# Two attentions in one long kernel: mask, bias and sink added by TensorE, softmax read from PSUM, rows scaled by GpSimd

## The diff under test

TensorE now writes bias and mask into the score banks as a product of the identity with the bias table (float32 in the neighbourhood attention, float32r in the other one), and accumulates the scores on top. The sinks enter as a 257th column of the scores, by one more product with the identity for each head. VectorE takes the maximum from PSUM, ScalarE takes the exponential from PSUM and writes the probabilities to SBUF, and GpSimd multiplies them with the reciprocal. The copies of the outputs, and in the neighbourhood attention those of the transposed values too, move from ScalarE to VectorE. The probabilities have four buffers instead of three; transposes and value products come one step later. The sliding-window attention has two output banks and one more warming product. The mask and the identity are copied to float32r before the query projection is evacuated. The loop of GpSimd over the slabs is split around the attentions.

```diff
--- before
+++ after
@@ -238,8 +242,15 @@
             return ybuf[:, k, 1:T + 1]
         sinks = cst[:, NCST - 16:NCST]
-        p_buf = yflat[:, 1536:3072].rearrange("p (b h k) -> p b h k", b=3, h=2)
-        pt_buf = yflat[:, 3072:4096].rearrange("p (b h a k) -> p b h a k", b=2, h=2, a=2)
+        p1_buf = yflat[:, 0:2056].rearrange("p (b h k) -> p b h k", b=4, h=2)
+        pt1_buf = yflat[:, 2056:3080].rearrange("p (b h a k) -> p b h a k", b=2, h=2, a=2)
+        na_bias = work[:, 12:24, :].rearrange("p k t -> p (k t)").rearrange("p (h k) -> p h k", h=8)
+        swa_mask = work[:, 18, :]
+        mask_r, ident_r = hid_hi[:, 0, :].rearrange("p (b k) -> p b k", b=2), hid_hi[:, 1, 0:128]
+        NEG_MAX, SUM, MAX, RECIP = 12, 16, 20, 24
+        def tiny(at, t, count=2):
+            return small[:, at + 2 * (t % count):at + 2 * (t % count) + 2]
         vb_buf = scratch[:, 2, :].rearrange("p (b k) -> p b k", b=2)
         vt_buf = scratch[:, 3, :].rearrange("p (b a k) -> p b a k", b=2, a=2)
...
+            def softmax(steps, recip, done):
+                for t in range(steps):
+                    pool.wait_ge(recip, t + 1)
+                    for h in range(2):
+                        p = p1_buf[:, t % 4, h, 0:256]
+                        inst = nc.gpsimd.tensor_scalar(p, p, tiny(RECIP, t, 4)[:, h:h + 1], None, ALU.mult)
+                    inst.then_inc(done, 1)
             lo(0, 0)
-            done = 1
+            split(1, FIRST["conv_branch"] + 1)
+            softmax(STEPS[0], S["at_recip"], S["at_p"])
+            done = FIRST["conv_branch"] + 1
             for name, n in POST_NO.items():
...
                     rwkv_pool()
                     done = FIRST["rwkv_o"] + 1
+                if name == "mixer1_post":
+                    split(done, FIRST["o2"] + 1)
+                    softmax(STEPS[1], S["sw_recip"], S["sw_p"])
@@ -638,24 +664,21 @@
                         post_slabs(f"ffn{f}_post", first + kt, hid_hi, hid_lo, kt=kt,
                                    eager=lambda: eager_out(key, first + kt, kt))
-            def attention(a, q_of, k_of, v_of):
-                g0, steps = 16 * a, STEPS[a]
-                for t in range(steps + 3):
-                    if a == 1 and t == 2:
-                        pe.wait_ge(banks_free[1], FIRST["o2"] // 2)
+            def attention_0():
+                steps = STEPS[0]
+                for t in range(steps + 4):
                     if t < steps:
                         if t >= 2:
-                            pe.wait_ge(S["at_max"], g0 + t - 1)
+                            pe.wait_ge(S["at_exp"], t - 1)
+                        tile, j = divmod(t, 4)
                         for h in range(2):
-                            for part, keys in enumerate(k_of(t, h)):
-                                n = 256 // len(k_of(t, h))
-                                inst = mm(ps[:, SCORE_BANKS[t % 2] + h, n * part:n * part + n], q_of(t, h), keys, start=True, stop=True)
+                            out = ps[:, SCORE_BANKS[t % 2] + h, 0:256]
+                            mm(out, c("ident"), na_bias[:, 2 * tile + h, 256 * NA_CLASS[j]:256 * NA_CLASS[j] + 256], start=True, stop=False)
+                            inst = mm(out, na_q(t, h), na_k(t, h)[0], start=False, stop=True)
                         inst.then_inc(S["at_s"], 1)
-                        if a == 1 and t < 3:
-                            stay_warm(1, bank=5)
-                    if a == 0 and 1 <= t <= steps:
-                        u = t - 1
+                    if 3 <= t <= steps + 2:
+                        u = t - 3
                         if u:
                             pe.wait_ge(S["at_vtok"], u)
                         pe.wait_ge(S["at_vblk"], u + 1)
@@ -663,29 +686,65 @@
                             inst = nc.tensor.transpose(ps[:, 5, 128 * part:128 * part + 128],
                                                        vb_buf[:, u % 2, 128 * part:128 * part + 128], c("ident"))
                         inst.then_inc(S["at_vt"], 1)
-                    if 2 <= t <= steps + 1:
-                        u = t - 2
-                        pe.wait_ge(S["at_p"], g0 + u + 1)
+                        pe.wait_ge(S["at_p"], u + 1)
                         if u >= 2:
-                            pe.wait_ge(S["at_ptsb"], g0 + u - 1)
+                            pe.wait_ge(S["at_ptsb"], u - 1)
                         for h in range(2):
                             for part in range(2):
                                 inst = nc.tensor.transpose(ps[:, TURN_BANKS[u % 2], 256 * h + 128 * part:256 * h + 128 * part + 128],
-                                                           p_buf[:, u % 3, h, 128 * part:128 * part + 128], c("ident"))
+                                                           p1_buf[:, u % 4, h, 128 * part:128 * part + 128], c("ident"))
                         inst.then_inc(S["at_pt"], 1)
-                    if t >= 3:
-                        u = t - 3
-                        pe.wait_ge(S["at_ptsb"], g0 + u + 1)
+                    if t >= 4:
+                        u = t - 4
+                        pe.wait_ge(S["at_ptsb"], u + 1)
+                        pe.wait_ge(S["at_vtok"], u + 1)
                         if u:
-                            pe.wait_ge(S["at_osb"], g0 + u)
-                        elif a == 0:
-                            pe.wait_ge(S["at_vtok"], u + 1)
+                            pe.wait_ge(S["at_osb"], u)
                         for h in range(2):
                             for part in range(2):
-                                v = vt_buf[:, u % 2, part, 64 * h:64 * h + 64] if a == 0 else v_of(u, h, part)
-                                inst = mm(ps[64 * h:64 * h + 64, 3, 0:128], v, pt_buf[:, u % 2, h, part, :],
+                                inst = mm(ps[64 * h:64 * h + 64, 3, 0:128], vt_buf[:, u % 2, part, 64 * h:64 * h + 64],
+                                          pt1_buf[:, u % 2, h, part, :], start=(part == 0), stop=(part == 1))
+                        inst.then_inc(S["at_o"], 1)
+            def attention_1():
+                steps = STEPS[1]
+                for t in range(steps + 4):
+                    if t == 3:
+                        pe.wait_ge(banks_free[1], FIRST["o2"] // 2)
+                    if t < steps:
+                        if t >= 2:
+                            pe.wait_ge(S["sw_exp"], t - 1)
+                        for h in range(2):
+                            out = ps[:, SCORE_BANKS[t % 2] + h, :]
+                            mm(out[:, 256:257], c("ident"), sinks[:, 2 * (t // 4) + h:2 * (t // 4) + h + 1], start=True, stop=True)
+                            for part, keys in enumerate(swa_k(t, h)):
+                                half = out[:, 128 * part:128 * part + 128]
+                                mm(half, ident_r, mask_r[:, min(t % 4, 1), 128 * part:128 * part + 128], start=True, stop=False)
+                                inst = mm(half, swa_q(t, h), keys, start=False, stop=True)
+                        inst.then_inc(S["sw_s"], 1)
+                        if t < 4:
+                            stay_warm(1, bank=5)
+                    if 3 <= t <= steps + 2:
+                        u = t - 3
+                        pe.wait_ge(S["sw_p"], u + 1)
+                        if u >= 2:
+                            pe.wait_ge(S["sw_ptsb"], u - 1)
+                        for h in range(2):
+                            for part in range(2):
+                                inst = nc.tensor.transpose(ps[:, TURN_BANKS[u % 2], 256 * h + 128 * part:256 * h + 128 * part + 128],
+                                                           p1_buf[:, u % 4, h, 128 * part:128 * part + 128], c("ident"))
+                        inst.then_inc(S["sw_pt"], 1)
+                    if t >= 4:
+                        u = t - 4
+                        pe.wait_ge(S["sw_ptsb"], u + 1)
+                        if u >= 2:
+                            pe.wait_ge(S["sw_osb"], u - 1)
+                        for h in range(2):
+                            for part in range(2):
+                                inst = mm(ps[64 * h:64 * h + 64, 3 + 2 * (u % 2), 0:128], swa_v(u, h, part), pt1_buf[:, u % 2, h, part, :],
                                           start=(part == 0), stop=(part == 1))
-                        inst.then_inc(S["at_o"], 1)
+                        inst.then_inc(S["sw_o"], 1)
             def waited():
@@ -1042,47 +1103,56 @@
                     else:
                         post_slabs(f"ffn{f}_post", first + n, head=last_pair)
-            def attention(a):
-                g0, steps = 16 * a, STEPS[a]
+            def attention_0():
+                steps = STEPS[0]
                 for t in range(steps + 3):
-                    if a == 0 and 1 <= t <= steps:
-                        u = t - 1
+                    if t < steps:
+                        act.wait_ge(S["at_max"], t + 1)
```

(133 more changed lines are left out.)

## What the kernel has to compute

```python
def neighbourhood_attention(q, k, v, rpb):          # 8 heads, 4 blocks of 128 queries x 256 keys
    s = jnp.einsum('brjqhd,brjkhd->bhrjqk', qb, kb).astype(jnp.float32) * (dh ** -0.5)
    s = jnp.where(jnp.asarray(mask), s + bias[None], NEG_INF)
    p = jax.nn.softmax(s, axis=-1).astype(v.dtype)
    o = jnp.einsum('bhrjqk,brjkhd->brjqhd', p, vb)

def swa_sinks(xq, k_sh, v_sh, w_q, b_q, w_o, b_o, sinks):   # 16 query heads, 4 blocks of 128 queries x 256 keys
    s = jnp.einsum('bnqkgd,bnskd->bnkgqs', q, kb).astype(jnp.float32) * (ATT_HEAD ** -0.5)
    s = jnp.where(valid[None, :, None, None], s, MASK_VALUE)
    p = jax.nn.softmax(jnp.concatenate([s, sink], axis=-1), axis=-1)[..., :-1]
    o = jnp.einsum('bnkgqs,bnskd->bnqkgd', p.astype(vb.dtype), vb)
    return o.reshape(B, T, Q_HEADS * ATT_HEAD) @ w_o + b_o
```

## The kernel as it stood

| what | value |
|---|---|
| time, median of 3 runs | 3258.42 us (3256.18 to 3265.27) |
| the profiled execution's own time | 3261.72 us |
| its span | 3259.9 us |
| mean granted TensorE clock | 0.966 |
| TensorE (PE) busy | 3054.4 us, 94% |
| VectorE (DVE) busy | 1088.8 us, 33% |
| ScalarE (ACT) busy | 958.1 us, 29% |
| GpSimd (POOL) busy | 1153.3 us, 35% |
| neighbourhood attention | first maximum at 174.7 us, last at 226.6 us |
| sliding-window attention | first maximum at 2712.8 us, last at 2800.7 us |

### Its profile

One profiled execution on the slowest core, in us unless ns is written; L12 is line 12 of the kernel. 1 busy time (PEld: TensorE's weight loads), 2 busy tenths in 40 slices (PEclk: granted clock), 3 DMA queues, 4 the chain that ended last, 5 costly groups with the idle time before them and its releaser, 6 DMA issues.

```text
span 3259.9 us, 48776 instructions
## 1 busy us (share of the span) xinstructions
PE 3054.4 (94%) x20648; PEld 2430.7 (75%) x20648; DVE 1088.8 (33%) x1489; ACT 958.1 (29%) x1191; POOL 1153.3 (35%) x317
## 2 busy tenths in 40 slices
PE   8979999999999967999997999998999997899999
PEld 6748778887888845778994688886888865678886
DVE  4451242223211265234444421116211156541212
ACT  3153232223222246322212322223222235531222
POOL 4304334343443432322210343444344341234334
PEclk9989999999999978999997999999999999999999
DMA  4202222222222212331101122222222220122222
GB/s 182 89 3 92 95 85 91 103 91 87 94 91 102 90 52 116 133 114 36 43 14 40 65 97 97 91 92 89 90 90 91 93 90 27 40 78 92 95 97 78
DMA packets 41560, 271.76 MB, mean 83 GB/s; under 512 B 4624, under 2 KB 4752, under 8 KB 11568
## 3 DMA queue, kind: packets, MB, share of 16 engines
q1 hardware_dynamic: 38304, 252.60, 22.0%
q10 hardware_dynamic: 3088, 16.65, 1.3%
HBM read 254.55 MB, written 14.68 MB: 83 GB/s over the span
## 4 chain that ended last, share of the span: by engine, by line
issue 63%; PE 16%; POOL 16%; DVE 4%; DVEq 1%; POOLq 0%; ACT 0%; DMA 0%; ACTq 0%
POOL w_lo L434 15%; PE ps L701 6%; PE ps L529 3%; PE ps L531 2%; PE ps L530 2%; PE ps L616 1%; DVE small L1467 1%; POOL x_res L497 1%; DVEq L1466 0%; DVE work L1326 0%; PE ps L623 0%; DVE work L1409 0%; DVE ybuf L1482 0%; DVEq L1406 0%; DVE x_res L1407 0%
## 5 line engine op out<-in xcount | busy, mean ns | idle before, releaser
L434 POOL TENSOR_TENSOR w_lo<-w_raw,w_hi 128x2048 fp32r<-128x2048 f32 x220 | 1024.5, 4657 | 1834.7 <-ACT w_hi L910 1825.5
L529 PE MATMUL ps<-act_hi,w_hi 128*128 128x512 f32 x2304 | 920.7, 400 | 47.0 <-DVE act_lo L1354 24.4
L530 PE MATMUL ps<-act_lo,w_hi 128*128 128x512 f32 x2304 | 914.2, 397 | 0.0
L531 PE MATMUL ps<-act_hi,w_lo 128*128 128x512 f32 x2304 | 913.8, 397 | 0.0
L910 ACT CAST w_hi<-w_raw 128x2048 fp32r<-128x2048 f32 x219 | 417.4, 1906 | 1038.9 <-PE ps L531 1014.8
L529 PEld LDWEIGHTS ps<-act_hi,w_hi 128*128 128x128 f32 x2304 | 437.0, 190 | 165.2 <-POOL w_lo L434 30.4
L530 PEld LDWEIGHTS ps<-act_lo,w_hi 128*128 128x128 f32 x2304 | 437.2, 190 | 102.8 <-issue 1.7
L531 PEld LDWEIGHTS ps<-act_hi,w_lo 128*128 128x128 f32 x2304 | 436.8, 190 | 102.9
L529 PE MATMUL ps<-hid_hi,w_hi 128*128 128x512 f32 x1120 | 444.2, 397 | 10.2 <-POOL w_lo L434 7.9
L531 PE MATMUL ps<-hid_hi,w_lo 128*128 128x512 f32 x1120 | 442.7, 395 | 0.0
L530 PE MATMUL ps<-hid_lo,w_hi 128*128 128x512 f32 x1120 | 442.5, 395 | 0.0
(11 more groups left out here) (254 smaller groups left out, 2393.8 us busy)
## 6 DMA issues: line engine op xcount, KB each, us to landing
w_raw<-stream SPq DMA_DIRECT2D x224, 1024.0 KB, 4.8
spill<-work ACTq DMA_DIRECT2D x5, 2048.0 KB, 6.3
scratch<-spill SPq DMA_DIRECT2D x24, 256.0 KB, 3.3
work<-bias_in SPq DMA_DIRECT2D x1, 3072.0 KB, 19.0
x_res<-x_in SPq DMA_DIRECT2D x2, 1024.0 KB, 8.2
spill<-area ACTq DMA_DIRECT2D x4, 512.0 KB, 4.9
work<-spill SPq DMA_DIRECT2D x1, 2048.0 KB, 8.6
area<-spill SPq DMA_DIRECT2D x7, 256.0 KB, 2.8
```

The lines of the kernel that those rows point to most:

```text
L434: tt(w_lo[:, s, :], w_raw[:, s, :], w_hi[:, s, :].bitcast(F32), ALU.subtract).then_inc(S["lo_made"], 1)
L529: mm(out, wh, hi[:, k, :], start=(k == 0), stop=False)
L530: mm(out, wh, lo[:, k, :], start=False, stop=False)
L531: return mm(out, wl, hi[:, k, :], start=False, stop=end)
```

## Expected

The prediction took TensorE to bound the causal step at about its old length. About 4 us gained in the causal attention, 2 more for an early clock, less 2 at the ends, gave 3255 us, range 3240 to 3270.

## On the chip

The edit cost 5.1% of the run time.

The changed kernel takes 3427.53 us (median of 4 runs, 3425.56 to 3429.58), the kernel before 3258.24 us. The ratio is 1.0509, 95% interval 1.049 to 1.0529.

The account below looks back on a forecast made before the run.

Parts of the forecast that it names:

- VectorE is relieved: Causal attention: without additions, sink operations and row scaling, VectorE's step falls to an estimated 1.5 us and bounds nothing.
- "About 2.8 us" of TensorE in a causal step: Causal attention: TensorE's old 1.94 us plus sink and mask products sum to about 2.8 us, as long as the old step.
- 0.44 us for two sink products: Causal attention: two one-column sink products add 0.44 us to TensorE's step.
- 0.4 us for four mask products: Causal attention: four mask products add 0.4 us to TensorE's step.
- counted as even: Neighbourhood attention: stage unchanged within 5 us; TensorE's step 3.0 us at full clock, about 5.5 us at half clock.
- I had put the bias products at 0.95 us a step: Neighbourhood attention: two bias products of 256 columns each add about 0.95 us a step to TensorE.
- the sign: Neighbourhood attention: denser TensorE work may bring the full clock back earlier; 2 us gained for a clock that returns early.
- The strongest way to the slow side: Neighbourhood half clock lasts as before, TensorE limiting; waits keep causal steps at 2.9 us: 3268 us; slower by over 0.3%: 0.23.

## Looking back

### Why the prediction was wrong

The prediction was 3255 us with a range of 3240 to 3270; the kernel took 3427.53 us.

**Main cause.** The new bias and mask products, though short, were put between score products that had run at the same time. TensorE runs the score products of the two heads of a step side by side, because they use different halves of its rows, as long as they follow each other. The change puts a product over all 128 rows in front of each score product and so pulls the heads apart. With only the order of the products changed, so that the heads stand together again, the kernel took 1.0045 times the time before instead of 1.0509, 3269 and 3278 us instead of 3427.53 us. So in these executions about 150 of the 169 us come from the order (0.0464 of 3258 us). They come in two parts: the separated score products take longer even at full clock, and TensorE stays at half clock for nearly the whole causal attention.

**VectorE is relieved: right, and by more than forecast.** With the bias, mask and sink products left out and the rest of the change kept, the kernel took 3219.65 us, 39 us less than before, and a causal step 1.95 us instead of 2.84 us. VectorE was busy 15.99 of 27 us there, 1.15 us a step, where I had put 1.5 us. Reading PSUM in maximum and exponential, scaling on GpSimd and the longer pipeline cost less than the rest frees; no run prices them one by one.

**"About 2.8 us" of TensorE in a causal step: this step failed.** The forecast rested on TensorE's work in a causal step coming out as long as the old step. I had added 0.44 us for two sink products and 0.4 us for four mask products to an old total of 1.94 us. At full clock the trace shows 0.21 us for a sink product from its start to the next one's, so that term was right, and about 0.25 us for a mask product, 1.0 us for four, so that term was too small by 0.6 us. The larger error was a term that is not in the sum: I took the score products to keep their time. Four of them took 0.72 us in a row and take 0.41 us each when separated, 1.65 us together. Scores, masks and sinks of a step went from 0.72 to 3.1 us at full clock; with 0.6 us each for transposes and value products that makes an estimated 4.3 us a step, not 2.8 us. Over 31 steps this part is 31 x (4.3 - 2.84) = 45 us.

The rows that could have said it were in the trace before. They are the scores, the transposes and the value products of a causal step:

```profile
2724.29 0.72 PE L653 MATMUL ps<-work 64*128 64x128 f32 x8
2725.94 0.66 PE L673 MATMUL ps<-cst,ybuf 128*128 128x128 f32 x4 [0.93 <-DVE ybuf L1482]
2727.17 0.66 PE L686 MATMUL ps<-ybuf,work 128*64 128x128 f32 x8 [0.57 <-ACT work L1085]
```

All move 128 columns an instruction. The eight instructions of the scores, over 64 rows each, fill nearly the time of the four transposes, which use all 128 rows and 128 columns of the engine. That suggests that two run at once. (The value products are no yardstick: they use all rows but only 64 columns of the engine each, and show the same doubled rate.) In the trace of the reordered kernel two score products of two heads take 0.49 us, exactly as long as one alone in the changed kernel.

Not all of the 1.65 us is lost overlap. With the bias, mask and sink products left out, four score products in a row take 0.66 us from their start to that of the transposes, and with the heads together a run of two takes 0.43 us, so a second pair adds only 0.23 us. As a pair takes as long as one product alone, one more product without overlap would add as much: one after another in a single run, four would take an estimated 0.41 + 3 x 0.23 = 1.10 us. By this estimate about 0.44 us of a step is lost overlap and about 0.55 us comes from breaking one run of score products into four. Putting the heads together mends both in part, and no run tells them apart.

The Trainium skill names both effects in TensorEngine Tiling (Array Packing), Tiling Modes: different tiles can load weights and multiply in parallel, and changing the tiling mode, not just the tile, drains TensorE. The trace agrees with the first: two products on the two row halves take 0.43 us, one alone 0.41 us. The second fits the order of the changed kernel, which alternates between the modes, and the estimated 0.55 us, but no run here prices the drain by itself.

**The neighbourhood attention was counted as even: wrong for the same reason.** I had put the bias products at 0.95 us a step. The timeline of the changed kernel (TensorE, full clock) has one product of 0.63 us after another, from start to start, bias (line 677) and scores (line 678) alternating; the last row is the start of the next step.

```profile
218.99 0.70 PE L677 MATMUL ps<-work,cst 128*128 128x256 f32 x2
219.62 0.70 PE L678 MATMUL ps<-work 64*128 64x256 f32 x2
220.25 0.70 PE L677 MATMUL ps<-work,cst 128*128 128x256 f32 x2
220.88 0.70 PE L678 MATMUL ps<-work 64*128 64x256 f32 x2
...
223.57 0.70 PE L677 MATMUL ps<-work,cst 128*128 128x256 f32 x2
```

The bias takes 1.26 us and the scores, 0.70 us for both heads before, take another 1.26 us. A step there is 223.57 - 218.99 = 4.58 us at full clock, where I had expected 3.1. With the heads together again the stage took 50.8 us from first to last maximum against 51.9 before, and 76.3 as changed. That it came out even is partly the clock: at full clock its step was 3.78 us against 4.58 as changed and about 3.15 before, but the full clock was there from about 180 us on.

**The clock: the sign was wrong.** I had written that denser work may bring the full clock back earlier. In the neighbourhood attention it came back at about 200 us before and at about 215 us after, and in three kernels with the same code up to there at about 230, 245 and 250 us; with the heads together it was back at about 180 us. In the causal attention both kernels lose it in the first steps: before, the granted clock was 0.72 and 0.85 in two stretches of 4 us and then 1.00 again (the third number from the end in the rows below); after, it was 0.50 from about 2740 us until the scores ended about 2969 us, with TensorE marked busy all the time.

```profile
2718.00:2722.00 4.00, 2.47 (x17) 1.70 (x16) 3.33 (x14) 2.47 (x10) 0.00 (x0) 0.72 0.00 0
2722.00:2726.00 4.00, 3.01 (x29) 2.21 (x28) 3.08 (x11) 2.62 (x12) 0.00 (x0) 0.85 0.00 0
```

At half clock a step is 7.45 us where I estimate 4.3 us, so this part is 31 x 3.15 = 98 us, the largest single one. Together with the 45 us above it makes the 143 us of this stage. The strongest way to the slow side that I named, a half clock in the neighbourhood attention as long as before and waits that keep causal steps at 2.9 us, ended at 3268 us. It was right that TensorE at half clock would be the limit, but only for the neighbourhood attention; in the causal attention it had waits where TensorE's own work was the limit, and no half clock at all.

**What holds the clock low.** In the order of the changed kernel it stayed at 0.50 with the mask in float32 as well (8.72 us a step, 3474 us) and without the one-column sink products (6.59 us a step, 3415 us), and with two more idle products of 255 columns a step it reached only 0.55 (8.50 us a step, 3475 us), a full clock that came back for single steps and was lost again. So neither the switch of type nor the short sink products alone are the cause, and this much idle width is no remedy. With the heads together it came back after about 20 us, in the one execution traced. The Trainium skill, TensorE: Matmul & The Clock Gate, Part 1, says that throttling is the default and that activity releases it. The trace agrees only in part: here a TensorE that the profile shows as busy 100% of the time was not released for 230 us. Busy time in the profile is thus not what the clock follows; what it follows, and so why the separated products hold it low, stays open.

**What remains with the heads together.** The reordered kernel is about 15 us above the kernel before and 54 us above the one without the added products (1.0045 against 0.988): the added products cost more than the additions on VectorE that they replace. Two sinks 0.46 us, four masks 0.71 us, the scores in two runs instead of one (0.86 instead of 0.66 us) and 1.19 us of transposes and value products make a causal step of 3.21 us at full clock, 3.46 us on average with the half clock of its start, against 2.84 before.

### What to carry to other kernels

Before a product is put between two others on TensorE, see whether these two ran at the same time: compare the time of a run of half-row products with that of products over all rows and columns. Added work is priced by its own time and by the overlap that it breaks, and products on different row halves should stay next to each other. Price a stage that TensorE bounds at both clocks: here one such stage stayed at half clock for about 230 us and cost 98 us more by it, and with the heads together the same work had the full clock back after 20 us in the execution traced.

### What the runs showed of the hardware that was not expected

- A TensorE marked busy all the time (40.00 of 40 us in each of two stretches) had a granted clock of 0.50 for about 230 us in the changed kernel, while one that was 68% busy (36.20 of 53 us) had 1.00 in the kernel before.
- An isolated float32 product over 64 rows and 128 columns takes 0.41 us at full clock from its start to the next product's, and two such on the two row halves also take 0.43 us (2772.36 - 2771.93).
- GpSimd multiplies 128x256 float32 values by a number for each row in 926 ns, where VectorE took 350 ns; the kernel with it and without the added products was still 39 us faster than the one before.
- The moment at which the full clock came back in the neighbourhood attention moved between about 215 and 250 us among four kernels that are the same up to there, and the time of that stage with it between 76.3 and 89.0 us.
